# Two-layer hybrid decoder step on one core: the residual additions at the block hand-overs issued by Pool instead of VectorE

## The chip, the core and the metric
One core of a Trainium2 chip runs the whole program in one launch. The metric is the device time of a run in microseconds (us), lower is better. The engines are PE (TensorE, the matmuls), DVE (VectorE), ACT (ScalarE), POOL (GpSimd) and SP (which only issues DMAs here). Each has its own instruction queue and they meet at semaphores.

## What is computed
Two layers of a decoder trunk work on 320 tokens (a prompt of 256, and 8 samples of 8) with a model width of 1024. Each layer has three residual blocks, and each block takes a normalized input and adds a normalized output back:

```python
h = x + 0.5 * _rmsnorm(_swiglu(_rmsnorm(x, gains[0]), f1g, f1u, f1d), gains[1])
m, s_hg, s_ssm, s_conv = _mixer(_rmsnorm(h, gains[2]), lb, ...)
h = h + _rmsnorm(m, gains[3])
h = h + 0.5 * _rmsnorm(_swiglu(_rmsnorm(h, gains[4]), f2g, f2u, f2d), gains[5])
```

The mixer is an HGRN2 recurrence beside a Mamba-2 one, between an input and an output projection. All data are float32.

## The kernel before, in words
The stream `X` lies in SBUF transposed: 128 partitions, 8 tiles of the width (`DT_`), 320 tokens. A "chunk" is two neighbouring tiles (128x640 elements), so a block hand-over handles four chunks; `CHUNKS` gives their order. Every float32 product is made from three passes: a high and a low half of the data (`XH`, `XL` or `HH`, `HL`) against a high and a low half of the weights (`WH`, `WL`). Weights come in units of 1 MB through two slots of `RAW`; SP fetches a unit when its slot is free (`lo_ready`), ACT makes `WH` (`split_hi`, L638), DVE makes `WL` (`split_lo`, L1016), PE multiplies. The order on each engine is the order of its code.

At the end of a block all 8 PSUM banks hold its output. ACT squares them, DVE adds the squares, PE sums over partitions with a matmul against `ONES` (L1548), ACT turns the sum into `RINV` (L687, L689). Then DVE's `post_norm(l, i, ...)` works through the chunks: `scale` writes `MS` from PSUM, `RINV` and the gain (two instructions, L1141), `add` adds it into `X` (one instruction, L1146, counted by `x_ready`). There are six such hand-overs: i = 0 after the first FFN of a layer (to the mixer), i = 1 after the mixer (to the second FFN), i = 2 after the second FFN (to the next layer, or in the last layer to the output).

What takes over differs:

- After i = 0, ACT squares each chunk of `X` (L699), PE sums the squares (L1556), ACT makes the next `RINV`, and only then DVE normalizes `X` (L1114), ACT and DVE make the halves, and the first unit of the mixer starts. Two scales are issued before the first add.
- After i = 1, and after i = 2 of the first layer, the next FFN uses `X` times its gain directly: per chunk ACT makes `XH` (L638) and the squares (L699), DVE makes the low half (`low_gained`, L1124), and PE sums the squares (L1502) and runs the chunk's 12 matmuls in `by_arrival`. DVE's order is scale(0), add(0), scale(1), low(0), add(1), scale(2), low(1), add(2), scale(3), low(2), add(3), low(3), and then `split_lo` of a weight unit.
- After the last one, PE transposes each chunk of `X` (L1896), ACT copies it out of PSUM and SP stores it.

POOL does `SR` = `SG` x `RINV` in the FFNs (L618) and several masks, products and clearings inside the mixer. It has nothing in its queue at the hand-overs.

Of the kernel before, what the change touches and what calls it, by code (L numbers as in the profile page):

```python
# [34 lines left out]
ALU = mybir.AluOpType  # L35
# [3 lines left out]
LAYERS = 2  # L39
# [56 lines left out]
CHUNKS = ((3, 0, 1, 2), (0, 1, 2, 3), (3, 0, 1, 2))  # L96
# [17 lines left out]
def trunk(nc, a, o):  # L114
    with ExitStack() as ctx:
        build(nc, a, o, ctx)


def build(nc, a, o, ctx):
# [4 lines left out]
    def place(name, shape, dtype, at):  # L124
        size = 4 if dtype in (F32, F32R, I32) else 1
        n = size
        for s in shape[1:]:
            n *= s
        assert at + n <= top, (name, at + n, top)
        return nc.alloc_sbuf_tensor_at(name, shape, dtype, offset=at), (at + n + 31) // 32 * 32  # L130

    at = base
    X, at = place("X", [P, DT_, T], F32, at)
# [54 lines left out]
    MS, e = place("MS", [P, DT_, T], F32, arena)  # L188
# [83 lines left out]
    def gain(l, i, k):  # L272
        return PALL[:, l, C_GAIN + 8 * i + k:C_GAIN + 8 * i + k + 1]
# [5 lines left out]
    def sig(name, per_layer=0, before=0):  # L279
        return Signal(ctx, nc, name, per_layer, before)  # L280
# [27 lines left out]
    scaled_ready = sig("scaled_ready", 24)  # L308
# [3 lines left out]
    x_ready = sig("x_ready", 12, 3)  # L312
# [111 lines left out]
    def unit(u0, i=None, step=2):  # L424

        if i is None:
            return u0 % 2, u0, u0 // 2
        return u0 % 2, i * step + u0, i * (step // 2) + u0 // 2
# [80 lines left out]
    def _(pool):  # L509
# [53 lines left out]
        def blocked_keys(g):  # L563

            nc.gpsimd.tensor_tensor(
                BMK[:], BTOK[0:NS, 2, g * P:(g + 1) * P].rearrange("p (o v) -> p o v", o=1).broadcast_to([NS, NB // 2, P]),
                BLK4[:].rearrange("p (b o) -> p b o", o=1).broadcast_to([NS, NB // 2, P]), ALU.mult).then_inc(bmk_ready.sem, 1)

        def mamba(l):

            pool.wait_ge(xc_ready.sem, xc_ready.after(l, 6))
            nc.gpsimd.tensor_tensor(CS[:, :, 0:3], XB[:, :, SEQ:PADP],
                                    ONES[:, 0:1].rearrange("p (a b) -> p a b", a=1).broadcast_to([P, CT, 3]),
                                    ALU.mult).then_inc(cs_ready.sem, 1)
            nc.gpsimd.tensor_copy(
                CS[:, :, 3:27].rearrange("p c (b j) -> p c b j", j=3),
                XB[:, :, PADP:].rearrange("p c (b j) -> p c b j", j=PADS)[:, :, :, SL:]).then_inc(cs_ready.sem, 1)

            pool.wait_ge(rem_ready.sem, rem_ready.after(l, 3))
            pool.wait_ge(cs_ready.sem, cs_ready.after(l, 2))  # L580
            for j, n in enumerate(TURNS):
                tn = TILES[n][1]
                pool.wait_ge(dtx_ready.sem, dtx_ready.after(l, j + 1))
                nc.gpsimd.tensor_tensor(
                    WX[0:tn, n, :].rearrange("p (h d) -> p h d", d=HD),
                    DTX[0:tn, n, :].rearrange("p (h d) -> p h d", d=HD),
                    REM[0:tn, n, :].rearrange("p (h o) -> p h o", o=1).broadcast_to([tn, MH, HD]),
                    ALU.mult).then_inc(wx_ready.sem, 1)

            nc.gpsimd.tensor_tensor(  # L590
                WXB[:].rearrange("p (h d) -> p h d", d=HD), DTX[:, 0, :].rearrange("p (h d) -> p h d", d=HD),
                REM[:, 3, :].rearrange("p (h o) -> p h o", o=1).broadcast_to([P, MH, HD]), ALU.mult).then_inc(wx_ready.sem, 1)
            nc.gpsimd.memset(CM[:], 0.0).then_inc(cm_ready.sem, 1)
            pool.wait_ge(cm_ready.sem, cm_ready.after(l, 1))
            for r in range(2):
                c = slice(SL * r, SL * r + SL)
                nc.gpsimd.tensor_copy(
                    CM[:, :, r].rearrange("p g (j c) -> p g j c", c=32)[:, :, :, c],
                    XC[:, 10:12, SEQ:T].rearrange("p g (j c) -> p g j c", c=2 * SL)[:, :, :, c]).then_inc(cm_ready.sem, 1)
            pool.wait_ge(btok_ready.sem, btok_ready.after(l, 3))  # L600
            blocked_keys(0)
            for i in range(PAIRS):
                pool.wait_ge(hts_turned.sem, hts_turned.after(l, i + 1))
                pool.wait_ge(e_ready.sem, e_ready.after(l, 4 * i + 4))
                s = SIN[i % 3]
                nc.gpsimd.tensor_tensor(
                    s[:], s[:],
                    DEC[:, i % 2].rearrange("p (b o) -> p b o", o=1).broadcast_to([P, NB, P]),
                    ALU.mult).then_inc(sdecayed.sem, 1)
                if i == 3:  # L610
                    pool.wait_ge(supd_ready.sem, supd_ready.after(l, 4))
                    blocked_keys(1)

        def ffn(l, f):

            def pair(j, par):
                pool.wait_ge(sg_ready.sem, sg_ready.after(l, j) + 1)
                nc.gpsimd.tensor_tensor(SR[:, par], SG[:, par],  # L618
                                        RINV[:].rearrange("p (o t) -> p o t", o=1).broadcast_to([P, 2, T]),
                                        ALU.mult).then_inc(sr_ready.sem, 1)  # L620

            with pool.Fori(0, 5) as i:
                for s in range(2):
                    pair(i * 2 + (11 * f + s), s)
            pair(11 * f + 10, 0)

        for l in range(LAYERS):
            ffn(l, 0)
            for g in range(2):
                hgrn(l, g)  # L630
            mamba(l)
            ffn(l, 1)


    @block.scalar
# [373 lines left out]
    def _(dve):  # L1009
        V = nc.vector  # L1010

        def split_lo(l, u):

            slot, n, _ = u
            dve.wait_ge(hi_ready.sem, hi_ready.after(l, n) + 1)
            V.tensor_tensor(WL[:, slot, :], RAW[:, slot, :], WH[:, slot, :].bitcast(F32), ALU.subtract).then_inc(lo_ready.sem, 1)  # L1016
# [42 lines left out]
        for h in range(2):  # L1059
            r, c = slice(32 * h, 32 * h + 32), slice(4 * h, 4 * h + 4)  # L1060
# [58 lines left out]
        def low_gained(l, i, n):  # L1119

            c = CHUNKS[i][n]
            dve.wait_ge(xh_ready.sem, xh_ready.after(l, 4 * i + n + 1))
            for k in (2 * c, 2 * c + 1):
                q = V.scalar_tensor_tensor(XL[:, k], X[:, k], gain(l, 2 * i, k), XH[:, k].bitcast(F32), ALU.mult, ALU.subtract)  # L1124
            q.then_inc(xl_ready.sem, 1)

        def post_norm(l, i, last_unit):

            for m in range(1, DT_ - 1):
                dve.wait_ge(postsq_ready.sem, postsq_ready.after(l, 8 * i + m + 1))  # L1130
                if m > 1:
                    dve.wait_ge(sqsum_ready.sem, sqsum_ready.after(l, 6 * i + m - 1))
                V.tensor_tensor(SQ[:, 0], SQ[:, 0], SQ[:, m], ALU.add).then_inc(sqsum_ready.sem, 1)
            dve.wait_ge(rinv_ready.sem, rinv_ready.after(l, 2 * i + 2))
            j = (1, 2, 0)[i]
            low = (lambda n: None) if i == 0 or (i == 2 and l + 1 == LAYERS) else (lambda n: low_gained(l + (i == 2), j, n))
            order = CHUNKS[j] if l + 1 < LAYERS or i < 2 else CHUNKS[1]

            def scale(c):
                for k in (2 * c, 2 * c + 1):  # L1140
                    V.scalar_tensor_tensor(MS[:, k], PS[:, k, 0:T], gain(l, 2 * i + 1, k), RINV[:], ALU.mult, ALU.mult).then_inc(scaled_ready.sem, 1)  # L1141

            def add(n):
                c = order[n]
                dve.wait_ge(scaled_ready.sem, scaled_ready.after(l, 8 * i + 2 * n + 2))
                V.tensor_tensor(X[:, 2 * c:2 * c + 2], X[:, 2 * c:2 * c + 2], MS[:, 2 * c:2 * c + 2], ALU.add).then_inc(x_ready.sem, 1)  # L1146

            scale(order[0])
            if i == 0:
                scale(order[1])  # L1150
            add(0)
            for n in range(1, 4):
                if i:
                    scale(order[n])
                    low(n - 1)
                elif n < 3:
                    scale(order[n + 1])
                add(n)
            low(3)
            if i < 2:  # L1160
                split_lo(l, unit(last_unit + 2))
            elif l + 1 < LAYERS:
                split_lo(l + 1, unit(1))
# [81 lines left out]

        def hgrn(l, g):
            PRE, KF, QF, _, GO = PROJ[g]

            def beside(place):
# [671 lines left out]
```

## Time and profile before

| | |
|---|---|
| median of 3 runs | 1950.45 us (1948.14 to 1950.9) |
| the profiled execution, its own time | 1951.21 us |
| its span, first to last instruction | 1949.4 us |
| PE busy | 1814.7 us, 93% of the span |
| DVE busy | 1020.9 us, 52% |
| ACT busy | 774.9 us, 40% |
| POOL busy | 245.6 us, 13% |
| DVE scales at hand-overs (L1141) | 48 instructions, median 543 ns |
| DVE adds at hand-overs (L1146) | 24 instructions, median 820 ns |

The profile is one execution. A line of the timeline has the start, the duration, the engine, the source line, the operation, what is written and read, and in brackets how long the engine had been idle and whom it waited for. Neighbouring instructions of a kind are merged ("x2"). Instructions in a row on one engine overlap by some hundredths of a microsecond in such records, so two scales of 0.54 us show as 1.00 to 1.01.

### The profile page before, as it was taken

How to read it: one execution, taken by the hardware profiler on the slowest of the kernel's cores; microseconds unless marked ns; L12 is line 12 of the kernel's file. 1: busy time of each engine (PE TensorE's matmuls, PEld its weight loads, DVE VectorE, ACT ScalarE, POOL GpSimd, SP SyncE). 2: the span in 40 equal slices, each digit the busy share in tenths (PEclk: the TensorE clock that was granted, in tenths of full speed). 3: DMA queues.
4: the chain of work that ended last, by engine and by line, in shares of the span. 5: the costliest groups of instructions: out<-in, count | busy, mean ns of one | idle time of the engine just before them, and what ended most of it. 6: DMA issues, size and time to landing. Idle time of an engine off the chain costs nothing.

```text
span 1949.4 us, 28997 instructions
## 1 busy us (share of the span) xinstructions
PE 1814.7 (93%) x12352; PEld 1709.0 (88%) x12352; DVE 1020.9 (52%) x1179; ACT 774.9 (40%) x900; POOL 245.6 (13%) x147
## 2 busy tenths in 40 slices
PE   7999989899987999999999999899998889899998
PEld 6999979887875789999989999798787758899997
DVE  5454344656556555543354443456575666544433
ACT  5444235222235445443344433432312554444423
POOL 0111000031113200110001110000302041011100
PEclk9999989999988999999999999899998989999998
DMA  4444424433343443444434444252433433344442
GB/s 143 147 151 151 151 89 130 119 114 119 93 133 109 141 130 108 151 151 151 150 105 145 147 145 151 76 176 65 125 108 114 131 116 114 109 151 151 151 151 70
DMA packets 237467, 250.12 MB, mean 128 GB/s; under 512 B 6920, under 2 KB 221648, under 8 KB 237382
## 3 DMA queue, kind: packets, MB, share of 16 engines
q1 hardware_dynamic: 199264, 230.18, 37.3%
q10 hardware_dynamic: 38118, 18.72, 3.5%
q8 instruction: 64, 1.05, 0.2%
q14 instruction: 21, 0.17, 0.0%
HBM read 228.36 MB, written 20.52 MB: 128 GB/s over the span
## 4 chain that ended last, share of the span: by engine, by line
PE 86%; ACT 5%; DVE 4%; DMA 1%; issue 1%; POOL 1%; ACTq 0%; SPq 0%; DVEq 0%; POOLq 0%
PE PS L1481 25%; PE PS L1482 24%; PE PS L1483 24%; PE PS L1586 4%; ACT WH L638 2%; PE PS L1502 1%; PE PS L1705 1%; DMA ssm_sample<-SIN 1%; PE PS L1556 1%; PE PS L1823 1%; DVE MS L1141 1%; DVE ACC L1234 0%; PE PS L1786 0%; PE PS L1613 0%; PE PS L1694 0%
## 5 line engine op out<-in xcount | busy, mean ns | idle before, releaser
L1016 DVE TENSOR_TENSOR WL<-RAW,WH 128x2048 fp32r<-128x2048 f32 x200 | 471.6, 2358 | 532.7 <-ACT WH L638 532.6
L1481 PE MATMUL PS<-XH,WH 128*128 128x320 f32 x2240 | 713.4, 318 | 22.2 <-DVE XL L1111 7.8
L638 ACT ACTIVATE WH<-RAW 128x2048 fp32r<-128x2048 f32 x200 | 382.7, 1914 | 852.4 <-PE PS L1483 831.8
L1482 PE MATMUL PS<-XL,WH 128*128 128x320 f32 x2240 | 701.0, 313 | 0.0
L1483 PE MATMUL PS<-XH,WL 128*128 128x320 f32 x2240 | 700.9, 313 | 0.0
L1481 PEld LDWEIGHTS PS<-XH,WH 128*128 128x128 f32 x2240 | 429.8, 192 | 45.6 <-issue 19.2
L1482 PEld LDWEIGHTS PS<-XL,WH 128*128 128x128 f32 x2240 | 429.2, 192 | 1.7 <-issue 0.8
L1483 PEld LDWEIGHTS PS<-XH,WL 128*128 128x128 f32 x2240 | 428.6, 191 | 0.0
L1481 PE MATMUL PS<-HH,WH 128*128 (+1 forms) x960 | 297.4, 310 | 7.4 <-DVE HF L1175 3.9
L1483 PE MATMUL PS<-HH,WL 128*128 (+1 forms) x960 | 296.6, 309 | 0.0
L1482 PE MATMUL PS<-HL,WH 128*128 (+1 forms) x960 | 296.6, 309 | 0.0
L618 POOL TENSOR_TENSOR SR<-SG,RINV 128x640 f32<-128x640 f32 x44 | 105.9, 2406 | 786.4 <-ACT SG L728 742.5
L1481 PEld LDWEIGHTS PS<-HH,WH 128*128 128x128 f32 x960 | 180.2, 188 | 9.0 <-DVE HF L1175 5.0
L1482 PEld LDWEIGHTS PS<-HL,WH 128*128 128x128 f32 x960 | 180.2, 188 | 0.0
L1483 PEld LDWEIGHTS PS<-HH,WL 128*128 128x128 f32 x960 | 180.2, 188 | 0.0
L1170 DVE TENSOR_TENSOR SG<-PS,RINV 128x640 f32<-128x640 f32 x44 | 36.3, 825 | 103.1 <-PE PS L1483 87.1
L1175 DVE TENSOR_TENSOR HF<-SR,PS 128x640 f32<-128x640 f32 x44 | 36.2, 822 | 95.9 <-PE PS L1483 64.8
L1586 PE MATMUL PS<-W 128*128 128x128 f32 (+1 forms) x544 | 73.9, 276 | 0.0
L1586 PEld LDWEIGHTS PS<-W 128*128 128x128 f32 (+1 forms) x544 | 65.0, 181 | 8.2
L638 ACT ACT_TABLE_LOAD x21 | 26.9, 1283 | 81.7 <-PE PS L1483 76.9
L548 POOL TENSOR_TENSOR VM<-VTOK,BLK 64x512 f32<-64x512 f32 x16 | 26.8, 1673 | 146.3 <-ACT VTOK L638 146.0
L1502 PE MATMUL PS<-SQ,ONES 128*128 128x320 f32 x64 | 25.5, 529 | 19.7 <-ACT SQ L699 14.4
(274 smaller groups left out, 1561.1 us busy)
## 6 DMA issues: line engine op xcount, KB each, us to landing
RAW<-w_in SPq DMA_DIRECT2D x52, 1024.0 KB, 5.3
RAW<-ffn_w_gate SPq DMA_DIRECT2D x44, 1024.0 KB, 5.3
RAW<-ffn_w_up SPq DMA_DIRECT2D x44, 1024.0 KB, 5.3
RAW<-ffn_w_down SPq DMA_DIRECT2D x44, 1024.0 KB, 4.9
RAW<-w_out SPq DMA_DIRECT2D x16, 1024.0 KB, 4.9
SIN<-state_ssm SPq DMA_DIRECT2D x16, 512.0 KB, 4.1
ssm_sample<-SIN SPq DMA_DIRECT2D x16, 512.0 KB, 4.1
SIN<-state_hgrn ACTq DMA_DIRECT2D x12, 512.0 KB, 4.4
```

Source lines behind the costliest of these rows:

```text
L548: nc.gpsimd.tensor_tensor(VM[:], *blocked(VTOK[0:NS, 2, h * KD:(h + 1) * KD], KD), ALU.mult).then_inc(vm_ready.sem, 1)
L618: nc.gpsimd.tensor_tensor(SR[:, par], SG[:, par], RINV[:].rearrange("p (o t) -> p o t", o=1).broadcast_to([P, 2, T]), ALU.mult).then_inc(s ...
L638: return nc.scalar.activation(out, in_, ACT.Copy, scale=scale)
L1016: V.tensor_tensor(WL[:, slot, :], RAW[:, slot, :], WH[:, slot, :].bitcast(F32), ALU.subtract).then_inc(lo_ready.sem, 1)
L1141: V.scalar_tensor_tensor(MS[:, k], PS[:, k, 0:T], gain(l, 2 * i + 1, k), RINV[:], ALU.mult, ALU.mult).then_inc(scaled_ready.sem, 1)
L1170: V.tensor_tensor(SG[:, par], PS[:, 4 * par:4 * par + 2, 0:T], RINV[:].rearrange("p (o t) -> p o t", o=1).broadcast_to([P, 2, T]), ALU.mul ...
L1175: V.tensor_tensor(HF[:, par], SR[:, par], PS[:, 4 * par + 2:4 * par + 4, 0:T], ALU.mult).then_inc(h_ready.sem, 1)
L1481: pe.matmul(out, wh, hi, start=first, stop=False)
L1482: pe.matmul(out, wh, lo, start=False, stop=False)
L1483: return pe.matmul(out, wl, hi, start=False, stop=last_)
L1502: q = pe.matmul(PS[:, 7, 0:T], ONES[:], SQ[:, k], start=(n == 0 and k == 2 * c), stop=(n == 3 and k > 2 * c))
L1586: q = pe.matmul(PS[0:tn, b + n, h * tn:(h + 1) * tn], lhs[:, h, t0:t0 + tn], rhs[:, h, t0:t0 + tn], start=True, stop=True)
```

## The change
The 24 adds leave DVE's queue. POOL gets a function `residual(l, i)` that waits for the same two scales of a chunk, does the same addition on the same tiles in the same order, and counts the same semaphore `x_ready`. It stands in POOL's program after the FFN's products and before the mixer's work (i = 0), after the mixer (i = 1) and after the second FFN (i = 2). DVE's other instructions keep their order.

```diff
+        def residual(l, i):
+
+            order = (CHUNKS[(1, 2, 0)[i]]) if l + 1 < LAYERS or i < 2 else CHUNKS[1]
+            for n, c in enumerate(order):
+                pool.wait_ge(scaled_ready.sem, scaled_ready.after(l, 8 * i + 2 * n + 2))
+                nc.gpsimd.tensor_tensor(X[:, 2 * c:2 * c + 2], X[:, 2 * c:2 * c + 2], MS[:, 2 * c:2 * c + 2], ALU.add).then_inc(x_ready.sem, 1)
+
         for l in range(LAYERS):
             ffn(l, 0)
+            residual(l, 0)
             for g in range(2):
                 hgrn(l, g)
             mamba(l)
+            residual(l, 1)
             ffn(l, 1)
+            residual(l, 2)
```

```diff
-            def add(n):
-                c = order[n]
-                dve.wait_ge(scaled_ready.sem, scaled_ready.after(l, 8 * i + 2 * n + 2))
-                V.tensor_tensor(X[:, 2 * c:2 * c + 2], X[:, 2 * c:2 * c + 2], MS[:, 2 * c:2 * c + 2], ALU.add).then_inc(x_ready.sem, 1)
-
             scale(order[0])
             if i == 0:
                 scale(order[1])
-            add(0)
             for n in range(1, 4):
                 if i:
                     scale(order[n])
                     low(n - 1)
                 elif n < 3:
                     scale(order[n + 1])
-                add(n)
             low(3)
```

## Rows read from the trace of the kernel before

**Rows 1.** The page's busy times: us, share, instructions.

```profile
PE 1814.7 (93%) x12352; PEld 1709.0 (88%) x12352; DVE 1020.9 (52%) x1179; ACT 774.9 (40%) x900; POOL 245.6 (13%) x147
```

**Rows 2.** Line L1146 by itself: minimum, median, maximum in ns.

```profile
L1146 DVE TENSOR_TENSOR X<-X,MS x24: 815/820/826, 266.7 to 1943.2; 128x640 f32<-128x640 f32 x24
```

**Rows 3.** Timelines of DVE, ACT and PE, hand-over i = 1 of layer 0.

```profile
729.53 1.01 DVE L1141 SCALAR_TENSOR_TENSOR MS<-PS,PALL,RINV 128x320 f32<-128x320 f32 x2 [2.51 <-ACT RINV L689]
730.57 0.83 DVE L1146 TENSOR_TENSOR X<-X,MS 128x640 f32<-128x640 f32 x1
...
732.48 1.01 DVE L1124 SCALAR_TENSOR_TENSOR XL<-X,PALL,XH 128x320 fp32r<-128x320 f32 x2 [0.16 <-ACT XH L638]
...
741.92 2.28 DVE L1016 TENSOR_TENSOR WL<-RAW,WH 128x2048 fp32r<-128x2048 f32 x1
...
731.43 1.01 ACT L638 ACTIVATE XH<-X,PALL 128x320 fp32r<-128x320 f32 x2
732.36 0.72 ACT L699 ACTIVATE SQ<-X 128x640 f32<-128x640 f32 x1
...
733.22 0.87 PE L1502 MATMUL PS<-SQ,ONES 128*128 128x320 f32 x1 [4.79 <-ACT SQ L699]
```

**Rows 4.** The chain that ended last: start, us, what.

```profile
740.78 1.08 PE PS L1502 x4
...
1693.36 2.47 PE PS L1502 x4
```

**Rows 5.** Timelines of DVE, ACT and PE, hand-over i = 0 of layer 0.

```profile
264.88 1.93 DVE L1141 SCALAR_TENSOR_TENSOR MS<-PS,PALL,RINV 128x320 f32<-128x320 f32 x4 [2.51 <-ACT RINV L689]
...
270.02 1.55 DVE L1146 TENSOR_TENSOR X<-X,MS 128x640 f32<-128x640 f32 x2
271.49 2.29 DVE L1016 TENSOR_TENSOR WL<-RAW,WH 128x2048 fp32r<-128x2048 f32 x1
...
270.87 1.47 ACT L699 ACTIVATE SQ<-X 128x640 f32<-128x640 f32 x2 [0.92 <-DVE X L1146]
274.99 0.53 ACT L687 ACTIVATE RINV<-PS,EPST 128x320 f32<-128x320 f32 x1 [2.64 <-PE PS L1556]
...
268.36 6.59 PE L1556 MATMUL PS<-SQ,ONES 128*128 128x320 f32 x16 [4.58 <-ACT SQ L699]
```

**Rows 6.** Timeline of DVE, the last hand-over, first and last lines.

```profile
1936.86 1.01 DVE L1141 SCALAR_TENSOR_TENSOR MS<-PS,PALL,RINV 128x320 f32<-128x320 f32 x2 [2.51 <-ACT RINV L689]
...
1943.24 0.82 DVE L1146 TENSOR_TENSOR X<-X,MS 128x640 f32<-128x640 f32 x1
```

**Rows 7.** Timelines of POOL and DVE in the first FFN.

```profile
41.11 1.63 POOL L618 TENSOR_TENSOR SR<-SG,RINV 128x640 f32<-128x640 f32 x1 [39.78 <-ACT SG L728]
52.04 3.06 POOL L618 TENSOR_TENSOR SR<-SG,RINV 128x640 f32<-128x640 f32 x1 [9.30 <-ACT SG L728]
...
42.87 0.82 DVE L1175 TENSOR_TENSOR HF<-SR,PS 128x640 f32<-128x640 f32 x1 [1.57 <-POOL SR L618]
...
51.38 2.29 DVE L1016 TENSOR_TENSOR WL<-RAW,WH 128x2048 fp32r<-128x2048 f32 x1 [1.19 <-ACT WH L638]
```

**Rows 8.** Timelines of POOL and DVE in the mixer.

```profile
416.73 1.03 POOL L548 TENSOR_TENSOR VM<-VTOK,BLK 64x512 f32<-64x512 f32 x1
...
434.65 1.91 POOL L558 TENSOR_TENSOR SIN<-SIN,PRE 128x1024 f32<-128x1024 f32 x1 [3.69 <-PE PS L1694]
436.52 4.37 POOL L538 TENSOR_TENSOR SUF<-ONES 128x1280 f32<-128x1280 f32 x1
...
416.80 1.22 DVE L1298 TENSOR_TENSOR SIN<-SIN,PS 128x1024 f32<-128x1024 f32 x1 [1.70 <-POOL SIN L558]
...
434.77 3.94 DVE L1016 TENSOR_TENSOR WL<-RAW,WH 128x2048 fp32r<-128x2048 f32 x1 [3.56 <-ACT WH L638]
```

**Rows 9.** Stretches: length, PE, PEld, DVE, ACT, POOL busy (instructions), granted clock, DMA.

```profile
735.00:737.00 2.00, 2.00 (x9) 1.80 (x8) 1.84 (x5) 0.91 (x2) 0.00 (x0) 0.58 0.00 0
...
1697.00:1699.00 2.00, 2.00 (x9) 2.00 (x9) 1.84 (x5) 1.64 (x3) 0.00 (x0) 0.50 0.00 0
```

## The prediction

> **What bounds the kernel now.** I read the page's busy times first: PE works 93% of the span, DVE about half of it, and POOL is nearly free [rows 1]. So time is gained or lost where PE stands still, and the share of DVE is no reason by itself. The 24 adds are 24 x 0.82 = 19.7 us of DVE's time [rows 2], but six hand-overs hold them all, and what counts is which of them PE waits for. So I next read the timelines of the hand-overs, one engine after the other.
>
> There are three patterns. After i = 1 (and i = 2 of the first layer, which has the same order) PE is idle 4.79 us until the squares of the first chunk arrive. The path in that gap is scale(0), add(0), `XH`, squares: the add starts 0.03 us after the scale ends at 730.54, ends at 731.40, ACT starts at 731.43 and finishes the squares at 733.08, PE starts at 733.22 [rows 3]. Later chunks are not waited for: in the stretch 735 to 737 PE is busy all the time [rows 9]. So of four adds only the first is on the path.
>
> After i = 0 PE is idle 4.58 us, then works through the squares for 6.59 us without a further long wait [rows 5]. Four chunks of four pieces each are 16 pieces; at full clock four pieces take 1.08 us [rows 4], so the last chunk's squares, ready at 270.87 + 1.47 = 272.34, are needed only at 274.95 - 1.08 = 273.87. The fourth add has 1.5 us to spare here. Behind the sum, PE, ACT and DVE run one after another, so a later sum delays everything.
>
> At the end of the program all four adds alternate with the scales and the last, ending at 1944.06, is on the path to the output [rows 6].
>
> **The price of an add on POOL.** The trace has no such add. The nearest row has the same shape, two full float32 inputs in SBUF and the same kind of instruction: 1.63 us when nothing disturbs it [rows 7]. I take this. From below, POOL's product of 1024 elements with an input repeated along the row takes 1.91 us [rows 8], which scaled to 640 is 1.19 us. From above, the same product beside DVE's `split_lo` takes 3.06 us [rows 7]. A result of POOL is also taken up later: its product ends at 42.74 and DVE starts at 42.87, 0.13 us, against 0.03 us behind DVE's add [rows 7, 3]. So 0.1 us more per crossing on the path.
>
> The Trainium skill (GPSIMD Engine Reference, section Elementwise — side-by-side cycle accounting) has 4497 ns for such an add of 2048 elements. Scaled to 640 that is an estimate of 1.41 us; with it the sum below would be about 4.9 instead of 6.0 us (0.7 for each of the three, 1.3 for each of the two, and 0.2 at the end). The measured product of the right length decides, because a fixed part does not scale.
>
> **Who waits for whom.** Two readings of the trace show that POOL and DVE exclude one another. DVE's `split_lo` starts at 51.38 and ends at 53.67 undisturbed, and POOL's product ends at 55.10, 1.43 us after it [rows 7]. In the other direction, `split_lo` starts at 434.77 while POOL works until 436.56, and takes 3.94 us instead of 2.29; POOL's next instruction, already started at 436.52, ends only at 440.89, 2.2 us after `split_lo` [rows 8]. So the one that waits gets its turn first, even against an instruction queued right behind. A DVE instruction that reads PSUM and one SBUF tensor is not held: 1.22 us beside a product of POOL that also takes its 1.03 [rows 8]. The scales are of that kind; low halves and `split_lo` are of the other.
>
> The Trainium skill (SBUF — State Buffer, section Who interferes with whom) says that a VectorE instruction with two SBUF inputs blocks a GpSimd one that reads SBUF, and the other way round, for the whole instruction. It speaks against this change and the rows agree; it doesn't say who goes first next, and without any blocking the sum would be 3.0 us.
>
> **i = 1 twice and i = 2 of layer 0, three times.** add(0): 1.63 - 0.83 = +0.80, and +0.1 for the crossing: +0.9 us. DVE runs no two-input work then: after scale(0) it does scale(1) and waits for `XH`. Removed from DVE are three adds between later scales and lows; this is worth nothing, since PE isn't waiting there. Are the later chunks late? low(0) comes 0.9 us later and waits for add(1) at worst 0.5 us more; add(2), behind low(1), ends at worst at about 738.2, its squares at 740.0, and they are needed at 740.78 + 0.9 [rows 4]. The last low half ends near 743, and `split_lo` behind it starts about 1.2 us later than at 741.92 [rows 3]. PE still has the last chunk in front of it, and the unit that SP fetches into the freed slot is not the next one used. Cover: about 1.5 us; if gone, the delay adds 1:1. Sum 3 x 0.9 = 2.7 us.
>
> **i = 0, twice.** Scales now run in a row, eight in 3.8 us, so DVE arrives at `split_lo` at 268.6 instead of 271.49. POOL's adds start at 265.95 and follow each other every 1.59 us: the first two end at 267.58 and 269.17, as now. `split_lo` has been waiting since 268.6, gets its turn at 269.15 and ends at 271.4. add(2) waits through it, ends 1.43 us later, 272.9, add(3) at 274.5, where it was 271.57. Crossing 0.13, squares 0.74: 275.35; PE starts the last four pieces at 275.4 and ends at 276.5 instead of 274.95. So the 1.5 us of cover are used up and +1.5 us remain. `split_lo` itself is done 2.4 us earlier, so SP fetches a unit earlier; ACT and PE don't wait for that one, and I put it at nothing. Sum 2 x 1.5 = 3.0 us. Without blocking add(3) would end at 272.35, its squares at 273.2, before 273.87: nothing.
>
> **The end, once.** scale(0) ends at 1937.87; four adds in a row, 1937.9 + 3 x 1.59 + 1.63 = 1944.3, against 1944.06, and the crossing: +0.35 us.
>
> Together 2.7 + 3.0 + 0.35 = 6.05, taken as +6.0 us. POOL's own later work isn't delayed: it idles at every hand-over (0.00 busy in the stretches [rows 9]), its next use is in the FFN or mixer many us later. Waiting on `scaled_ready` stands last in the queue each time and holds up nothing; SP is not passed. The profiled execution has a span of 1949.4 and a time of 1951.21 us, so it would become a span of 1955.4 and 1957.2; against the median of the runs, 1950.45, the forecast is 1956.5 us.
>
> **Rivals.**
> - *The clock stays low longer* (0.24). After the idle PE resumes at half its rate (granted 0.5, so 1.2 instead of 2.4 GHz). After i = 1 of layer 0 it resumes at 733.22 and the clock rises within the stretch to 737 (0.58); in layer 1 it resumes at 1693.36 and the clock is still 0.50 at 1699 [rows 3, 4, 9]. The stretch at half rate thus varies by some 2.3 us, worth 1.2 us of matmuls. Later resumptions and the new gap within the squares after i = 0 could cost that at each of five hand-overs: +6, together +12, 1962.5. Against it: the lots may also fall the other way, and runs of one kernel differ by under 3 us.
> - *POOL's add is cheap* (0.14). With 1.19 us: 3 x 0.46 = +1.4; at i = 0 add(2) gets in ahead of `split_lo` and add(3) ends near 272.7, within the cover, so nothing; at the end add(3) ends at 1942.5, up to -1.4. Sum 0, up to +0.8 where the transposes at half rate don't keep up: about 1950.8.
> - *`split_lo` doesn't hold the adds* (0.10), because POOL's queued add gets its turn first or the add isn't held. Then 2.7 + 0 + 0.35: 1953.5. Against it is the pair of rows at 434 to 440.
> - *Faster* (0.05). Places: the same five hand-overs. If PE resumed so that the clock rises sooner, each could give back up to 1.2 us at the first and another at the second resumption after i = 0. Seven times 1.2 = 8.4 against 6.0: -2.4; with a slightly cheaper add it passes -3.9, 1946. It decides only where nearly all lots fall well, and more often than in the runs shown.
> - That the change doesn't do what it says is excluded: the adds have only this place.
>
> **The numbers.** +6.0 with chance 0.47, from +4.3 to +8 by the bounds of price and clock. From 0.2% (3.9 us, about what a measurement of this kernel can tell from no change) on it counts as slower: 0.47 + 0.24 = 0.71, and 0.01 of the near ones for 0.72; the two small rivals give "same" 0.23, and 0.05 is faster. The range runs from the cheap add (1951.0) to the low clock at nearly all places (1962.0). The likeliest case alone has 1954.7 to 1958.5.
>
> **What the profile after would show.** The adds as POOL rows of about 1.6 us, the third after i = 0 about 3 us; PE's idle time before L1502 5.7 instead of 4.79; L1556 ending 11.6 us after the first scale starts instead of 10.1; `split_lo` after i = 0 taking 2.8. DVE's busy time falls by about 18 us, PE's hardly changes. I would be wrong if adds took under 1.3 us, if the later chunks ran out of cover (PE waiting for `XL` in `by_arrival`), or if the stretches at half clock changed in number.

## The result and the profile after

The changed kernel takes 1961.16 us (median of 5 runs), the kernel before 1949.34 us in the 5 runs that now stand beside it. Run against run the ratio is 1.0054, with an interval of 1.0039 to 1.0070: +10.5 us, between +7.6 and +13.7. So it is slower, by more than the +6.0 us that were forecast and within the range up to 1962.0. (One run at a much lower clock, 1991.54 us, is left out of the ratio; the median of the other four is 1960.2.) The profiled execution took 1961.55 us, with a span of 1959.7.

The page of the changed kernel, its busy times, and the group of POOL's adds (busy us, mean ns, idle before) among POOL's groups of instructions:

```profile
PE 1820.6 (93%) x12352; PEld 1714.6 (87%) x12352; DVE 1012.9 (52%) x1155; ACT 774.2 (40%) x900; POOL 287.8 (15%) x171
```

```profile
L632 POOL TENSOR_TENSOR X<-X,MS 128x640 f32<-128x640 f32 x24 | 42.0, 1769 | 483.8 <-DVE MS L1151 483.8
```

DVE has 24 instructions fewer, POOL 24 more with 42.0 us. DVE's busy time falls by only 8 us instead of 20, and most of the reason is seen further down. PE's instructions are as many as before, but it is busy 5.9 us longer [rows 1], and the mean granted clock of the span is 0.957 instead of 0.964.

**Hand-over i = 1, layer 0.** Timelines of DVE, POOL, ACT and PE of the changed kernel:

```profile
738.64 1.93 DVE L1151 SCALAR_TENSOR_TENSOR MS<-PS,PALL,RINV 128x320 f32<-128x320 f32 x4 [2.51 <-ACT RINV L699]
742.34 1.23 DVE L1134 SCALAR_TENSOR_TENSOR XL<-X,PALL,XH 128x320 fp32r<-128x320 f32 x2 [1.78 <-ACT XH L648]
743.49 1.00 DVE L1151 SCALAR_TENSOR_TENSOR MS<-PS,PALL,RINV 128x320 f32<-128x320 f32 x2
744.41 2.29 DVE L1134 SCALAR_TENSOR_TENSOR XL<-X,PALL,XH 128x320 fp32r<-128x320 f32 x2
```

```profile
739.73 3.03 POOL L632 TENSOR_TENSOR X<-X,MS 128x640 f32<-128x640 f32 x2 [68.88 <-DVE MS L1151]
744.57 1.78 POOL L632 TENSOR_TENSOR X<-X,MS 128x640 f32<-128x640 f32 x1 [1.81 <-DVE MS L1151]
```

```profile
741.30 1.01 ACT L648 ACTIVATE XH<-X,PALL 128x320 fp32r<-128x320 f32 x2 [0.89 <-POOL X L632]
742.22 0.72 ACT L709 ACTIVATE SQ<-X 128x640 f32<-128x640 f32 x1
```

```profile
743.08 0.87 PE L1505 MATMUL PS<-SQ,ONES 128*128 128x320 f32 x1 [5.54 <-ACT SQ L709]
```

From the first scale to PE's resumption it is 743.08 - 738.64 = 4.44 us, where it was 733.22 - 729.53 = 3.69 [rows 3]: +0.75 us. Of this 0.71 are the longer first add (two in a row take 3.03 us; one by itself takes 1.54 in experiment 12), and the rest is POOL's slightly later start behind the scale. The pair of low halves took 1.01 us. The first pair now takes 1.23 us, the second and the third 2.29: POOL gets its turn between the two low halves, and the second one waits for the add. That is 2.8 us at each of the three hand-overs in front of an FFN, 8.3 of the 11.7 us by which DVE's saving fell short. PE doesn't wait for it: its waits for `XL` are the same two in both traces (7.8 us in total, at the mixers' starts).

**Hand-over i = 0, layer 0**, the same engines:

```profile
263.85 3.76 DVE L1151 SCALAR_TENSOR_TENSOR MS<-PS,PALL,RINV 128x320 f32<-128x320 f32 x8 [2.51 <-ACT RINV L699]
267.53 2.60 DVE L1026 TENSOR_TENSOR WL<-RAW,WH 128x2048 fp32r<-128x2048 f32 x1
```

```profile
264.94 8.08 POOL L632 TENSOR_TENSOR X<-X,MS 128x640 f32<-128x640 f32 x4 [84.20 <-DVE MS L1151]
```

```profile
268.02 0.74 ACT L709 ACTIVATE SQ<-X 128x640 f32<-128x640 f32 x1 [0.77 <-POOL X L632]
271.56 0.74 ACT L709 ACTIVATE SQ<-X 128x640 f32<-128x640 f32 x1 [2.80 <-POOL X L632]
```

```profile
267.30 4.40 PE L1559 MATMUL PS<-SQ,ONES 128*128 128x320 f32 x8 [4.55 <-ACT SQ L709]
272.35 1.34 PE L1559 MATMUL PS<-SQ,ONES 128*128 128x320 f32 x4 [0.64 <-ACT SQ L709]
273.85 1.34 PE L1559 MATMUL PS<-SQ,ONES 128*128 128x320 f32 x4 [0.15 <-ACT SQ L709]
```

The adds come in twos with the weights' low half between them: four take 8.08 us, where four undisturbed ones would take 6.0. ACT's squares of the third chunk come 3.54 us after those of the second. The sum ends at 275.19, 11.34 us after the first scale starts, against 274.95 - 264.88 = 10.07 [rows 5]: +1.27 us.

**The end.** DVE, then POOL, then PE:

```profile
1947.27 3.76 DVE L1151 SCALAR_TENSOR_TENSOR MS<-PS,PALL,RINV 128x320 f32<-128x320 f32 x8 [2.51 <-ACT RINV L699]
```

```profile
1948.36 6.02 POOL L632 TENSOR_TENSOR X<-X,MS 128x640 f32<-128x640 f32 x4 [83.65 <-DVE MS L1151]
```

From the first scale to the end of the span it is 1959.7 - 1947.27 = 12.43 us, against 1949.4 - 1936.86 = 12.54 [rows 6]: -0.1 us. POOL's four adds in a row (6.02) keep up with the scales and adds that alternated on DVE.

**And the rest.** The chain of waits shows the sums over partitions that begin each hand-over. The first to the third, kernel before:

```profile
262.42 1.37 PE PS L1548 x8
727.08 1.37 PE PS L1548 x8
973.73 1.37 PE PS L1548 x8
```

and after:

```profile
261.40 1.37 PE PS L1551 x8
736.19 1.37 PE PS L1551 x8
984.82 1.37 PE PS L1551 x8
```

The first distance holds the mixer of layer 0: 464.7 us before, 474.8 after, +10.1 us, of which the hand-over explains 1.3. The same distance in layer 1 (1221.53 to 1687.22 before, 1232.12 to 1697.96 after) grew by 0.15 us only, although the same 1.3 us were added to it. Inside the mixers no instruction was edited. The stretch between the two sums shows what differs: length; PE, PEld, DVE, ACT, POOL busy; then the granted clock. Before:

```profile
262.42:727.08 464.66, 418.41 (x2932) 372.32 (x2932) 274.28 (x375) 175.58 (x258) 69.72 (x48) 0.94 0.38 117
```

After:

```profile
261.40:736.19 474.79, 427.74 (x2932) 380.52 (x2932) 273.08 (x371) 175.49 (x258) 78.17 (x52) 0.92 0.37 114
```

PE runs the same 2932 matmuls and is busy 9.3 us longer with them; the time in which it isn't busy grew by 0.8 us only. Added up over short stretches of the same window, the granted clock stands at 0.5 (1.2 instead of 2.4 GHz) for 54.6 us before and for 75.2 us after. These 20.6 us more at half rate could hold back at most 10.3 us of PE's work, and 9.3 is near that.

The distance from the second to the third sum (hand-over i = 1 and the FFN behind it) grew as well, from 246.65 to 248.63 us, by 2.0 us where the first add explains 0.75. Here the clock after PE's resumption is what the rival of the prediction spoke of. Before, then after:

```profile
733.22:736.00 2.78, 2.78 (x6) 2.00 (x7) 2.62 (x6) 1.64 (x3) 0.00 (x0) 0.50 0.00 0
```

```profile
743.08:749.00 5.92, 5.92 (x17) 5.02 (x18) 5.92 (x10) 3.03 (x6) 3.08 (x2) 0.50 0.00 0
```

The clock rises within the microsecond behind each of these stretches (mean 0.66 before, 0.89 after), so PE works at half rate for about 3.5 us before and 6.1 us after, worth some 1.3 us of matmuls. At the next two hand-overs in front of an FFN it went the other way: those distances shrank by 0.5 and 0.3 us in spite of an added 0.75 each.

### The profile page after: what moved, and what is told of

It reads as the page before. It is cut to its first block, busy times and chain, and to the rows that moved or that the text cites. A ratio compares the mean times of both kernels' runs of the same rounds, so it can differ in the third digit from the quotient of the medians.

```text
span 1959.7 us, 28997 instructions
## 1 busy us (share of the span) xinstructions
PE 1820.6 (93%) x12352; PEld 1714.6 (87%) x12352; DVE 1012.9 (52%) x1155; ACT 774.2 (40%) x900; POOL 287.8 (15%) x171
## 4 chain that ended last, share of the span: by engine, by line
PE 86%; ACT 5%; DVE 3%; POOL 2%; DMA 1%; issue 1%; ACTq 0%; SPq 0%; DVEq 0%; POOLq 0%
PE PS L1484 25%; PE PS L1486 24%; PE PS L1485 24%; PE PS L1589 4%; ACT WH L648 2%; PE PS L1505 1%; POOL X L632 1%; PE PS L1708 1%; DMA ssm_sample<-SIN 1%; PE PS L1616 1%; PE PS L1826 1%; DVE ACC L1237 0%; POOL WX L584 0%; DVE WL L1026 0%; PE PS L1766 0%
## 5 line engine op out<-in xcount | busy, mean ns | idle before, releaser
L632 POOL TENSOR_TENSOR X<-X,MS 128x640 f32<-128x640 f32 x24 | 42.0, 1769 | 483.8 <-DVE MS L1151 483.8
L1178 DVE TENSOR_TENSOR HF<-SR,PS 128x640 f32<-128x640 f32 x44 | 36.2, 822 | 96.0 <-PE PS L1486 64.8
```

The lines of the kernel that those rows point to most:

```text
L632: nc.gpsimd.tensor_tensor(X[:, 2 * c:2 * c + 2], X[:, 2 * c:2 * c + 2], MS[:, 2 * c:2 * c + 2], ALU.add).then_inc(x_ready.sem, 1)
L1178: V.tensor_tensor(HF[:, par], SR[:, par], PS[:, 4 * par + 2:4 * par + 4, 0:T], ALU.mult).then_inc(h_ready.sem, 1)
```

## The experiments

Ratios are against the kernel before, run beside each kernel on the same chip, with their 95% interval; microseconds behind them are the ratio times 1950. "Bare" is the delay that the timelines of the hand-overs explain by themselves, without the clock. The traces are of one execution each, so a table of them behind the experiments shows where time was lost, and the ratios show how much is lost on average.

**1. Only the hand-overs i = 0 on POOL.** In the four partial kernels (1, 2, 3 and 12), POOL's `residual` and DVE's `add` ask the same condition:

```diff
+def on_pool(l, i, n):
+    return i == 0
...
             for n, c in enumerate(order):
+                if not on_pool(l, i, n):
+                    continue
...
             def add(n):
+                if on_pool(l, i, n):
+                    return
```

> Only the two hand-overs i = 0 (after the first FFN) have their adds on POOL; DVE does the other 16. Theory M (the mechanism of the prediction, plus stretches at half clock that fall as they will and are tied to no hand-over): +3.0 us by the forecast's steps, or +2 by what the changed kernel's trace shows of add and split_lo, the later adds again held by split_lo (about 3.5 us for the third). Rival P (putting the i = 0 adds on POOL does something to the mixer behind it, where the changed kernel loses 10 us in layer 0): +9 to +10, with the loss between the first and the second hand-over's output statistics.

Ratio 1.0039 (1.0018 to 1.0060): +7.6 us (3.5 to 11.7), bare +2.6. Neither theory holds as it was written. The 12 runs lie in two bunches, four from 1950.2 to 1954.0 and eight from 1961.4 to 1967.8 us. The same program, on the same data, gives both; the mean granted clock is 0.959 to 0.962 in the first and 0.952 to 0.958 in the second bunch. Which bunch an execution falls into is thus not decided by the program alone, and the slower bunch has the lower clock. Rival P, a fixed effect of POOL's adds on the mixer, doesn't explain the lower bunch, and theory M not the upper one. The trace, of an execution in the upper bunch, lost in both mixers alike (+7.0 and +6.4 us, each with 1.3 of bare cost).

**2. Only the three in front of an FFN** (`i == 1 or (i == 2 and l == 0)`).

> Only the three hand-overs in front of an FFN after i = 1 and i = 2 of layer 0 have their adds on POOL. Theory M: the first add 1.54 us instead of 0.83, the crossing 0.05: 3 x 0.8 = +2.4 us, nothing for later chunks. Rival Q (the second and third low halves are slower than their cover, 2.29 instead of 1.02 us as the changed kernel's trace shows, and PE waits for them): PE would show idle time before L1481 behind XL, and the kernel would be +5 or more.

Ratio 1.0042 (1.0027 to 1.0057): +8.2 us (5.3 to 11.1), bare 3 x 0.75 = +2.3. That is more than theory M gives. Rival Q has the size but not the cause: PE's waits for `XL` are two of 7.8 us in total at the mixer's start, in this kernel, in the one before and in the changed one alike, and none is in `by_arrival`. The trace shows the extra in two places: the part behind hand-over i = 1 grew by 2.0 us, as in the changed kernel, and the mixer of layer 1 by 4.3 us, though its own hand-over kept its adds on DVE. The mixer of layer 0, which has no moved add ahead of it, kept its length within 0.2 us.

**3. Only the last hand-over** (`i == 2 and l == LAYERS - 1`).

> Only the last hand-over's adds on POOL. Theory M: -0.1 to +0.35 us, so no measurable difference; a difference of over 3 us would say that the clock's lots alone move the time of an otherwise equal kernel by that much, since nothing else is edited.

Ratio 0.9991 (0.9974 to 1.0008): -1.8 us (-5.1 to +1.6), no difference. With no edit in front of 1936 us, the parts of the trace before it keep their lengths within 0.2 us. A cost of the four slow adds at the end isn't seen, which fits the -0.1 us of the changed kernel's trace.

**4. The changed kernel, `split_lo` behind the fourth add.**

```diff
+            if i == 0:
+                dve.wait_ge(x_ready.sem, x_ready.after(l, 4))
             if i < 2:
                 split_lo(l, unit(last_unit + 2))
```

> The changed kernel, with DVE waiting at i = 0 for the fourth add before it starts split_lo. Theory M (split_lo holds two adds): the four adds run in 6.1 us instead of 8.1, the squares are in time for PE, the sum after i = 0 ends 1.5 us earlier than in the changed kernel, at both places: 2 to 3 us faster than the changed kernel. Rival: if the adds are slow by themselves, no gain.

Ratio 1.0036 (1.0020 to 1.0051): +7.0 us. The timelines of POOL and PE in this kernel:

```profile
265.77 6.04 POOL L632 TENSOR_TENSOR X<-X,MS 128x640 f32<-128x640 f32 x4 [84.20 <-DVE MS L1151]
```

```profile
268.13 6.58 PE L1561 MATMUL PS<-SQ,ONES 128*128 128x320 f32 x16 [4.55 <-ACT SQ L709]
```

The four adds take 6.04 instead of 8.08 us, and PE's sums run through in 6.58 us as in the kernel before [rows 5]. So `split_lo` was what held them, and the bare cost at i = 0 is gone. In time the kernel is 3.5 us better than the changed one by the two ratios, but the intervals overlap: the trace settles this, the time alone wouldn't. And +7.0 us stay where only 3 x 0.75 are explained. The mixer of layer 0 is back at 464.6 us in this trace; the part behind i = 1 has its +2.0 us, and the mixer of layer 1 has +5.0 us with no delay at its own hand-over.

**5 and 6. The same delays without POOL.** All adds stay on DVE; spare products of DVE, whose results nobody reads, delay the chunk.

```diff
+            def pause(k):
+                for to in (HF[:, 0], HF[:, 1], SG[:, 0], SG[:, 1])[:k]:
+                    V.tensor_tensor(to, PS[:, 6:8, 0:T], RINV[:].rearrange("p (o t) -> p o t", o=1).broadcast_to([P, 2, T]), ALU.mult)
+            if i == 1 or (i == 2 and l == 0):
+                pause(1)
             scale(order[0])
```

> The kernel before, all adds on DVE, with one spare product of DVE (128x640, 0.74 us, result unused) in front of the first scale at the three hand-overs i = 1 and i = 2 of layer 0. It gives the delay of the first chunk that the adds on POOL gave there, without POOL. Theory T (the time behind a late resumption of PE is lost to the clock, whoever caused it): as much as the experiment with POOL at the same three places, some +6 to +9 us. Rival C (something of POOL: the low halves of 2.29 us, crossings): the bare 3 x 0.74 = +2.2 us.

Ratio 1.0023 (1.0002 to 1.0043): +4.5 us (0.4 to 8.4). The interval holds rival C and reaches into theory T's range, so the time leaves it undecided. The trace says more: with no POOL instruction moved, the part behind i = 1 took 248.62 us, as in the three kernels with POOL's first add there (248.62 to 248.63). In the kernel before and in experiments 1, 3, 10 and 12 it is 246.63 to 246.67, in 6 to 9 (delayed earlier, not there) 247.40 to 247.86. So this part of the loss is the same with DVE's delay of 0.75 us as with POOL's. Its mixer of layer 1 is 8.6 us longer than before.

In the other, `if i == 0 and n == 2: pause(4)` stands in front of the fourth scale and the third add.

> The kernel before with four spare products of DVE (2.96 us) in front of the third add at the two hand-overs i = 0, where the third add on POOL was held by 2 us or more. Theory T: as with POOL at the same places: +8 to +11 us, in some runs +2 to +4. Rival C: 2 x 1.4 = +2.8 us and no more.

Ratio 1.0060 (1.0036 to 1.0084): +11.7 us (7.0 to 16.4). Its bare cost of 2.8 us lies far below the interval. No POOL instruction was moved, so the loss doesn't need POOL. What these kernels share is that PE is fed later; DVE's later work and the fetch of weights shift along with it, and this was not tested apart.

**7 to 10. One pause of rising length, at i = 0 of layer 0 alone** (`if i == 0 and l == 0: pause(k)` in front of the first scale; 1, 3, 4 and 6 products, with one scale-like instruction of 0.47 us besides in the third).

> The kernel before with one spare product of DVE (0.74 us) in front of the first scale at i = 0 of layer 0 alone. Without the clock: +0.74. Theory T (each shift deals the stretches at half clock anew): a time that differs from +0.74 by some microseconds, either way, with another total of half-clock stretches in the mixer of layer 0.

> The same with three spare products (2.2 us). Without the clock: +2.2. Theory T: not on a line with the one of 0.74 us; if the cost grows in proportion to the pause (2.2 to 3 times), the theory that it depends on where in time PE resumes falls, and a later start of PE simply costs more than its length.

> The kernel before with spare DVE products of 3.4 us together in front of the first scale at i = 0 of layer 0 alone. So far 0.74 us there cost 1.6 and 2.2 us cost 5.3 us. Theory G (a later resumption costs more than its length, and the more the longer): 7 to 9 us. Theory T (what it costs depends on where in time PE resumes, so it goes up and down with the pause): anything else, the bare 3.4 us among it.

> The same with 4.4 us. Theory G: 9 to 12 us, more than with 3.4 us in any case. Theory T: no order between the two; the extra over the bare pause is again anything from 0 to 5 us.

The expectation for 3.4 us quotes differences of medians (1.6 and 5.3 us); the table goes by the ratios. The first two ran on one chip, the last two on another, each beside the kernel before.

| pause | ratio | interval | in us | over the pause |
|---|---|---|---|---|
| 0.74 us | 1.0010 | 0.9998 to 1.0021 | +1.9 | +1.2 |
| 2.2 us | 1.0020 | 1.0007 to 1.0033 | +3.9 | +1.7 |
| 3.4 us | 1.0018 | 1.0006 to 1.0030 | +3.5 | +0.1 |
| 4.4 us | 1.0057 | 1.0044 to 1.0070 | +11.1 | +6.7 |

The first two alone would fit a delay that costs some twice its length. The third refutes it: at most 5.9 us where theory G wanted 7 to 9. And 1.0 us more of pause then costs 7.6 more, with intervals apart. So the cost isn't in proportion to the pause. That it depends on where in time PE resumes is the reading that fits, not something measured by itself. The mixer of layer 0, from sum to sum, with 3.4 us:

```profile
262.83:731.56 468.73, 418.51 (x2932) 372.27 (x2932) 277.67 (x380) 175.49 (x258) 69.31 (x48) 0.94 0.38 116
```

With 4.4 us:

```profile
261.79:736.64 474.85, 424.12 (x2931) 377.94 (x2931) 280.12 (x381) 175.59 (x258) 70.02 (x48) 0.92 0.37 114
```

The first has PE's busy time and the clock of the kernel before, the second the clock of the changed one. The length of this part is 468.7 and 474.8 us. One microsecond more of pause on DVE brings a loss as large as the change's in this part, with no add moved.

**11. The changed kernel with 0.74 us of pause at the same place.**

> The changed kernel with one spare DVE product of 0.74 us in front of the first scale at i = 0 of layer 0. Theory G: +1.5 to +2 over the changed kernel, so some +12 over the kernel before. Theory T: the changed kernel is already off the place that the kernel before has, and a further shift costs little or gives something back: between +7 and +12 over the kernel before.

Ratio 1.0065 (1.0052 to 1.0077): +12.7 us, against +10.5 without it. Inconclusive: the interval (10.1 to 15.0) reaches both theories.

**12. A version made of what was learnt**: the adds of i = 0 on POOL with `split_lo` behind them, the second to fourth add in front of the FFNs, and no other.

```diff
+def on_pool(l, i, n):
+    return i == 0 or (n > 0 and (i == 1 or l + 1 < LAYERS))
...
+            if i == 0:
+                dve.wait_ge(x_ready.sem, x_ready.after(l, 4))
```

> A version made of what the experiments showed: POOL has the eight adds after i = 0, with DVE's split_lo behind the fourth, and the second to fourth add of the three hand-overs in front of an FFN; DVE keeps the first add of those and all four of the last. 17 of 24 adds leave DVE and none of them is one that PE waits for. Theory M: the resumptions of PE stand where they stood, so the kernel is the same as before within 1.5 us. If DVE's relief were worth something it would be faster; if adds off the path matter, slower by 2 us or more.

Ratio 0.9999 (0.9985 to 1.0013): no difference. Its hand-over i = 1, DVE and then POOL:

```profile
730.87 0.82 DVE L1165 TENSOR_TENSOR X<-X,MS 128x640 f32<-128x640 f32 x1
731.61 1.00 DVE L1158 SCALAR_TENSOR_TENSOR MS<-PS,PALL,RINV 128x320 f32<-128x320 f32 x2
732.77 2.26 DVE L1141 SCALAR_TENSOR_TENSOR XL<-X,PALL,XH 128x320 fp32r<-128x320 f32 x2 [0.16 <-ACT XH L655]
```

```profile
732.69 1.54 POOL L639 TENSOR_TENSOR X<-X,MS 128x640 f32<-128x640 f32 x1 [70.66 <-DVE MS L1158]
736.04 1.80 POOL L639 TENSOR_TENSOR X<-X,MS 128x640 f32<-128x640 f32 x1 [1.81 <-DVE MS L1158]
```

The first add is back at 0.82 us, the low halves behind it take 2.26 us. 17 of 24 adds have left DVE, and the time changed by between -2.9 and +2.5 us. So no gain from DVE's relief and no cost of the slow low halves can be seen. No version beat the kernel before clear of the noise.

**The mixers in the traces** (all but that of experiment 11, whose profiled execution took 1993.6 us). The table has the distance between the sums in front of and behind a mixer, as the difference from the kernel before, the bare delay that the edit puts into it, and the time at a granted clock of 0.5 in it (54.6 and 54.7 us in the kernel before). "Nothing ahead" means that the edit delayed no hand-over up to and with the one in front of that mixer.

| kernel | mixer of layer | distance | bare | at half rate |
|---|---|---|---|---|
| experiments 2, 3, 4, 5, 12 (nothing ahead) | 0 | -0.2 to +0.1 | 0 | 54.6 to 54.7 |
| pause 0.74 | 0 | -2.4 | 0.7 | 47.8 |
| pause 2.2 | 0 | +11.5 | 2.2 | 78.5 |
| pause 3.4 | 0 | +4.1 | 3.4 | 58.0 |
| pause 4.4 | 0 | +10.2 | 4.4 | 71.7 |
| pause at the third add | 0 | +1.6 | 1.4 | 54.7 |
| changed kernel | 0 | +10.1 | 1.3 | 75.2 |
| only i = 0 | 0 | +7.0 | 1.3 | 68.3 |
| pause 0.74 | 1 | +6.1 | 0 | 68.3 |
| pause 2.2 | 1 | +2.2 | 0 | 58.0 |
| pause 3.4 | 1 | +1.3 | 0 | 58.1 |
| pause 4.4 | 1 | -0.4 | 0 | 54.7 |
| pause at the third add | 1 | +3.1 | 1.4 | 58.0 |
| changed kernel | 1 | +0.15 | 1.3 | 51.1 |
| only i = 0 | 1 | +6.4 | 1.3 | 68.2 |
| only the three in front of an FFN | 1 | +4.3 | 0 | 64.8 |
| `split_lo` behind the adds | 1 | +5.0 | 0 | 64.9 |
| pause at the three | 1 | +8.6 | 0 | 75.2 |
| experiments 3 and 12 | 1 | -0.1 and -1.0 | 0 | 54.6 |

What a mixer takes beyond the bare delay goes with its time at half rate, at 0.34 to 0.49 us per microsecond wherever that time changed by more than 6 us. With nothing ahead the mixer of layer 0 keeps its time within 0.2 us and that of layer 1 within 1.0. A shift can also gain: the pause of 0.74 us made the first mixer 2.4 us shorter and the second 6.1 longer. The trace with 2.2 us is of the slowest of its 11 runs (1965.76 us; the median is 1956.42), so a single trace doesn't stand for the mean.

## Why the prediction came out as it did

- *Direction and range: right, the range in part by the rival.* Slower, because only the first add of a hand-over is on PE's path in front of an FFN, and it takes longer on POOL. The measured 1961.2 us lies outside what the likeliest case alone gave (1954.7 to 1958.5); it is inside the full range because that was drawn up to the low clock at nearly all places.
- *The price of an add: right within 0.1 us.* 1.54 us undisturbed for 1.63 forecast from the product of the same shape; the lower bound of 1.19, from a product with a repeated input, would have misled. The add of 2048 elements in the Trainium skill (GPSIMD Engine Reference, section Elementwise — side-by-side cycle accounting), scaled to 640, is an estimate of 1.41 us. This case's trace puts the add 0.13 us above it.
- *The first adds: +2.3 us for +2.7.* This is 0.75 each instead of 0.9; the add was shorter and ACT took its result up 0.03 us behind it, not 0.13.
- *The adds after i = 0: +2.6 for +3.0.* Turn for turn as forecast, add, add, `split_lo`, add, add. The fourth experiment took `split_lo` away and with it the cost. The Trainium skill (SBUF — State Buffer, section Who interferes with whom) has the blocking; the traces agree, and add that the waiting engine gets its turn before the next queued instruction of the other, also between two low halves (2.29 us instead of 1.01).
- *Later chunks, DVE's relief, POOL's other work: nothing, as far as can be seen.* Experiment 12 bounds the first two at 2.9 us either way. DVE's busy time fell by 8 us and not by the 18 forecast, because the prediction didn't see that POOL's adds hold the low halves too; this cost no time.
- *The end: -0.1 for +0.35.* Too small to matter.
- *The clock: the term that failed in size.* Together the steps are 2.3 + 2.6 - 0.1 = +4.8 us. The measured +10.5 leave 5.7. The profiled execution, whose span grew by 10.3, shows 8.8 us beyond the bare cost in the part with the mixer of layer 0, where the time at half rate differs by 20.6 us, 1.2 beyond it behind the first i = 1, and some 4.5 us given back at other places. The step that failed is the one that put this at nothing in the likeliest case, because "the lots may also fall the other way". The rival that the clock stays low longer was the truer one in size (+12). It was looked for in only one of the two places, though: at the resumptions of PE in the hand-overs, 1.2 us each. There it did come as priced (+1.2 us at the first i = 1), and there the lots fell both ways, as the next two hand-overs gave back about as much each. The large part came in the mixer of layer 0, which the prediction never priced. The last sign of being wrong that it named, another number of stretches at half clock, did come true (25 instead of 22 in the two traces). Over the whole kernel the lots didn't fall evenly: of six kernels with a pause none gained on its bare delay by its ratio, and for two, the one at the third add and the one of 4.4 us, the interval excludes the bare delay.

It is shown that delays by DVE alone, without POOL, bring such a loss, that the lost time goes with the time at half rate, and that the loss isn't in proportion to the delay (1.2, 1.7, 0.1 and 6.7 us beyond pauses of rising length; only the step from the third to the fourth is clear of noise). Why the place of the kernel before is among the good ones isn't shown; that it may owe this to having been selected by time can't be told from these runs. Whether the remaining 5.7 us in the ratio come from the mixer of layer 0 in every run isn't shown either, since the profile is one execution; single executions of the kernel before went from 1947.3 to 1966.1 us.

## What to carry to other kernels

Moving an instruction to an idle engine helps only if the engine it leaves is the one that is waited for at that moment; price it where the bottleneck stands still, one hand-over at a time, and keep the first link of each chain on the faster engine. In these traces a DVE instruction with two SBUF inputs and a POOL instruction that reads SBUF exclude each other. So work that moves to POOL makes its neighbours on DVE longer (a pair of low halves 2.29 us instead of 1.01), and what DVE starts early can delay what POOL still has to do (four adds 8.08 us instead of 6.04). Before a difference of a few tenths of a percent is put down to an edit, compare the granted clock between the same two events in both traces, and shift the kernel by a pause of the same size: if the pause costs as much, the edit's own cost may be only its delay. Repeat the runs, because one trace shows one execution.

## What the runs showed of the hardware that wasn't expected

- A pause of 3.4 us of DVE at one hand-over costs 3.5 us, one of 4.4 us costs 11.1 us. In the mixer behind it the granted clock stands at 0.5 for 58.0 us with the first and for 71.7 us with the second, and PE is busy 418.5 and 424.1 us with the same matmuls.
- With nothing delayed ahead of it, the mixer of layer 0 takes nearly the same time in six traces of different kernels (464.45 to 464.77 us), with 54.6 to 54.7 us at half rate. Behind a delay of 0.7 to 4.4 us its time at half rate is anything from 47.8 to 78.5 us.
- The same program with the same data (experiment 1) falls into two bunches, 1950.2 to 1954.0 and 1961.4 to 1967.8 us, their means 11 us apart, with a mean granted clock of 0.959 to 0.962 and 0.952 to 0.958. The Trainium skill (TensorE: Matmul & The Clock Gate, section Part 1: The HAM clock gate) says that the gate's watching doesn't start anew with a kernel, so that the moment of the rise varies from run to run. The bunches are compatible with this; no run here shows that it is their cause.
